# A decoder layer on one core: six modulation sums as high and low halves in one-pass products, and the up projection's rows by two pairs

**Trace summary.** One profiled execution on the slowest core, in us unless ns is written; L12 is line 12 of the kernel. 1 busy time (PEld: TensorE's weight loads), 2 busy tenths in 40 slices (PEclk: granted clock), 3 DMA queues, 4 the chain that ended last, 5 costly groups with the idle time before them and its releaser, 6 DMA issues.

```text
span 1611.0 us, 22795 instructions
## 1 busy us (share of the span) xinstructions
PE 1582.9 (98%) x8317; PEld 1345.9 (84%) x8317; DVE 1170.2 (73%) x1294; ACT 815.8 (51%) x1002; POOL 14.8 (1%) x21
## 2 busy tenths in 40 slices
PE   5999999999999999999999999999999999999998
PEld 4878899987878888888888888888888888888887
DVE  5898666689877688889776666676666666789453
ACT  6445463476667644434345655555455555433332
POOL 0000010000000000000000000000000000000000
PEclk9999999999999999999999999999999999999999
DMA  9999788566757899989984655555655565899663
GB/s 350 337 373 376 254 290 285 192 234 226 277 194 254 276 334 381 338 309 390 321 306 131 196 188 193 190 185 185 194 189 188 182 194 190 332 370 325 206 205 110
DMA packets 197876, 412.79 MB, mean 256 GB/s; under 512 B 16882, under 2 KB 21534, under 8 KB 197294
## 3 DMA queue, kind: packets, MB, share of 16 engines
q1 hardware_dynamic: 190848, 408.02, 73.8%
q10 hardware_dynamic: 6958, 3.83, 1.0%
HBM read 406.28 MB, written 5.26 MB: 255 GB/s over the span
## 4 chain that ended last, share of the span: by engine, by line
PE 92%; DMA 2%; DVE 2%; ACT 2%; issue 1%; SPq 0%; ACTq 0%; DVEq 0%
PE ps L1488 90%; DMA early<-in_w_ada 2%; DVE colacc L1033 1%; ACT w_hi L586 1%; DVE w_lo L982 1%; ACT hr L624 0%; ACT h L935 0%; PE ps L1853 0%; PE ps L1809 0%; PE ps L1742 0%; DVE xr L1395 0%; PE ps L1644 0%; PE ps L1885 0%; DVE acc L993 0%; PE ps L1659 0%
## 5 line engine op out<-in xcount | busy, mean ns | idle before, releaser
L586 ACT ACTIVATE w_hi<-stage 128x1024 fp32r<-128x1024 f32 x528 | 552.1, 1058 | 722.1 <-PE ps L1488 626.8
L982 DVE TENSOR_TENSOR w_lo<-stage,w_hi 128x1024 fp32r<-128x1024 f32 x528 | 639.9, 1222 | 349.1 <-ACT w_hi L586 347.6
L1488 PE MATMUL ps<-h,w_hi 128*128 128x512 f32 x1408 | 336.8, 391 | 1.7 <-ACT w_hi L586 1.5
L1488 PEld LDWEIGHTS ps<-h,w_hi 128*128 128x128 f32 x1408 | 258.4, 188 | 52.9 <-ACT w_hi L586 2.4
L1488 PE MATMUL ps<-w_hi,h_hi 128*128 128x512 f32 x608 | 246.7, 406 | 2.4 <-ACT xnT L613 1.6
L1488 PE MATMUL ps<-w_lo,h_hi 128*128 128x512 f32 x608 | 238.6, 392 | 0.0
L1488 PE MATMUL ps<-w_hi,h_lo 128*128 128x512 f32 x608 | 238.3, 392 | 0.0
L1488 PEld LDWEIGHTS ps<-h,w_lo 128*128 128x128 f32 x1408 | 180.5, 191 | 6.9
L1488 PE MATMUL ps<-h,w_lo 128*128 128x256 f32 x1408 | 182.6, 283 | 0.0
L1488 PEld LDWEIGHTS ps<-w_hi,h_hi 128*128 128x128 f32 x608 | 115.2, 189 | 30.1 <-issue 3.3
L1488 PE MATMUL ps<-w_hi,g_hi 128*128 128x512 f32 x352 | 137.8, 391 | 0.0
(11 more groups left out here) (249 smaller groups left out, 1720.5 us busy)
## 6 DMA issues: line engine op xcount, KB each, us to landing
stage<-in_w_in SPq DMA_DIRECT2D x184, 512.0 KB, 5.0
stage<-in_w_ffn_up SPq DMA_DIRECT2D x176, 512.0 KB, 3.5
ada<-in_w_ada SPq DMA_DIRECT2D x96, 512.0 KB, 6.6
stage<-in_w_ffn_down SPq DMA_DIRECT2D x88, 512.0 KB, 4.8
early<-in_w_ada SPq DMA_DIRECT2D x64, 512.0 KB, 7.1
ada<-in_w_in SPq DMA_DIRECT2D x32, 512.0 KB, 4.8
stage<-in_w_branch_gla SPq DMA_DIRECT2D x32, 512.0 KB, 7.1
stage<-in_w_out SPq DMA_DIRECT2D x32, 512.0 KB, 5.3
```

The costliest lines, as they stand in the source:

```text
L586: act.activation(w_hi[:, u.slot(k)], stage[:, u.slot(k)], ACT.Copy).then_inc(hi_done, 1)
L982: TT(w_lo[:, u.slot(k)], stage[:, u.slot(k)], w_hi[:, u.slot(k)].bitcast(F32), ALU.subtract).then_inc(lo_done, 1)
L1488: return pe.matmul(out, lhsT, rhs, start=start, stop=stop, skip_group_check=True)
```

**Starting point.**

- median of 3 runs: 1615.05 us (1614.66 to 1615.33)
- profiled execution, its own time: 1612.74 us
- its span: 1611.0 us
- TensorE products busy: 1582.9 us, 98%
- VectorE busy: 1170.2 us, 73%
- ScalarE busy: 815.8 us, 51%
- mean granted TensorE clock: 0.995

**Computes.**

```python
mod = silu(c) @ w_ada + b_ada                       # 2048 -> 6 * 2048
shift1, scale1, gate1, shift2, scale2, gate2 = jnp.split(mod, 6, axis=-1)
h = modulate(rms_norm(x, norm1_gain), shift1, scale1)   # h * (1 + scale) + shift
aq, ak, av, gq, gk, gv, gr, glr, ga, gb = jnp.split(h @ w_in, offsets, axis=-1)
y_attn = sliding_window_attention(aq, ak, av, ...)
y_gla = gated_linear_attention(gq, gk, gv, ...)
merged = sigmoid(ga) * (y_attn @ w_branch_attn) + sigmoid(gb) * (y_gla @ w_branch_gla)
x = x + gate1 * (merged @ w_out)
h2 = modulate(rms_norm(x, norm2_gain), shift2, scale2)
x = x + gate2 * conv_ffn(h2, w_ffn_up, ..., w_ffn_down)
```

**Change tried.** For the six groups, ScalarE writes a rounded copy `acc_hi` of `acc`, VectorE the difference `acc_lo`, and `reduce_mod` multiplies both with two columns of rounded ones, in 16 one-pass products. The copy and the subtraction stand at fixed places in the two engines' lists. Ahead of the up projection, the last sum goes before the last transposes, the rstd is taken for each half of the tokens by itself, filler products drop from 2 + 9 to 4, and pairs of rows are formed two at a time.

```diff
+SPLIT_SUMS = (0, 1, 2, 3, 6, 7)
...
-    modp = b4[:, 0:ADA_COLS]
-    modp7 = psum[:, 1, 0:ADA_COLS]
+    modp = b4[:, 0:2 * ADA_COLS:2]
+    modp7 = psum[:, 1, 0:2 * ADA_COLS:2]
...
ScalarE
+            own(act.activation(one[:], ones[:, 0:8], ACT.Copy))
+            def sums_hi(e):
+                act.wait_ge(ada_done, (e + 1) * KT)
+                act.activation(acc_hi[e][:], acc[:], ACT.Copy).then_inc(acc_hi_done, 1)
...
                 if n == 3:
+                    sums_hi(0)
                     exps(0, (u, 9))
...
                 hi(u, 10)
+                if g == 3:
+                    sums_hi(1)
                 hi(u, 11)
...
                 hi(u, 10)
+                if n == GH - 1:
+                    sums_hi(2)
                 hi(u, 11)
...
                 for k in range(AHEAD, 8 + AHEAD):
                     hi(Run(first + 12), k)
+                    if k == AHEAD + 5 and 3 + i in SPLIT_SUMS:
+                        sums_hi(3 + i)
...
+                    if b == 2 and k == AHEAD + 5:
+                        sums_hi(7)
...
-            square_sums(3)
-            act.wait_ge(n2_sum, 1)
-            act.activation(rs2[:], rs2[:], ACT.Sqrt, scale=1.0 / D, bias=eps[:, 0:1]).then_inc(n2_rstd, 1)
+            for t in range(2):
+                square_sum(3, t)
+                act.wait_ge(n2_sum, t + 1)
+                act.activation(rs2[:, t:t + 1], rs2[:, t:t + 1], ACT.Sqrt, scale=1.0 / D, bias=eps[:, 0:1]).then_inc(n2_rstd, 1)
...
VectorE
+            def sums_lo(e):
+                dve.wait_ge(acc_hi_done, SPLIT_SUMS.index(e) + 1)
+                TT(acc_lo[:], acc[:], acc_hi[e][:].bitcast(F32), ALU.subtract).then_inc(acc_lo_done, 1)
...
                 lo(u, 10)
+                if n == 3:
+                    sums_lo(0)
                 lo(u, 11)
...
                 dve.tensor_copy(gv[:, g], ps_tok[:, par]).then_inc(ps_free[par], 1)
+            sums_lo(1)
...
                 lo(u, 11)
+                if n == GH - 1:
+                    sums_lo(2)
...
+                    if k == AHEAD + 5 and 3 + i in SPLIT_SUMS:
+                        sums_lo(3 + i)
...
+                    if b == 2 and k == AHEAD + 5:
+                        sums_lo(7)
...
                     TT(x1[:, 0, cols], gated[:, 0], x1[:, 0, cols], ALU.add).then_inc(x1_half, 1)
+                    dve.wait_ge(x1sq_done, 7)
+                    dve.tensor_reduce(rs2[:, 0:1], ssq[:, 0], AX.X, ALU.add).then_inc(n2_sum, 1)
...
+            def diagonal(t):
+                dve.wait_ge(n2_rstd, t + 1)
+                own(dve.reciprocal(rs2[:, t:t + 1], rs2[:, t:t + 1]))
+                TS(diag2[:, t * P:(t + 1) * P], ident[:], rs2[:, t:t + 1], None, ALU.mult).then_inc(diag2_done, 1)
+
+            diagonal(0)
             dve.wait_ge(x1sq_done, 8)
-            dve.tensor_reduce(rs2[:], ssq[:], AX.X, ALU.add).then_inc(n2_sum, 1)
-            dve.wait_ge(n2_rstd, 1)
-            own(dve.reciprocal(rs2[:], rs2[:]))
-            for t in range(2):
-                f = TS(diag2[:, t * P:(t + 1) * P], ident[:], rs2[:, t:t + 1], None, ALU.mult)
-            f.then_inc(diag2_done, 1)
+            dve.tensor_reduce(rs2[:, 1:2], ssq[:, 1], AX.X, ALU.add).then_inc(n2_sum, 1)
+            diagonal(1)
...
             h2_lo_of(1)
+            h2_f(2)
+            h2_f(3)
+            h2_lo_of(2)
             lo(Run(U_WOUT + 24), 6 + AHEAD)
-            h2_f(2)
-            h2_lo_of(2)
+            h2_lo_of(3)
             lo(Run(U_WOUT + 24), 7 + AHEAD)
-            h2_f(3)
-            h2_lo_of(3)
-            for pair in range(4, 8):
+            for pair in (4, 6):
                 h2_f(pair)
+                h2_f(pair + 1)
                 h2_lo_of(pair)
+                h2_lo_of(pair + 1)
                 lo(Run(U_UP), pair)
+                lo(Run(U_UP), pair + 1)
...
TensorE
             def reduce_mod(e, dst=b4):
-                pe.wait_ge(ada_done, (e + 1) * KT)
+                pe.wait_ge(acc_lo_done, SPLIT_SUMS.index(e) + 1)
                 if e:
                     pe.wait_ge(mod_ready, e)
                 for j in range(ADA_COLS):
-                    f = mm(dst[:, j:j + 1], acc[:, j * P:(j + 1) * P], ones[:, 0:1], True, True)
+                    cols = slice(j * P, (j + 1) * P)
+                    mm(dst[:, 2 * j:2 * j + 2], acc_hi[e][:, cols], one[:, 0:2], j == 0)
+                    f = mm(dst[:, 2 * j:2 * j + 2], acc_lo[:, cols], one[:, 0:2], False, True)
                 f.then_inc(mod_red, 1)
...
             x1_turn(2)
-            keep_busy(b7, 2)
-            x1_turn(3)
             pe.wait_ge(ps_free[0], 16)
             reduce_mod(7, psum[:, 1])
-            pe.wait_ge(diag2_done, 1)
-            mm(rs_b, ones[:], diag2[:], True, True).then_inc(rs_row, 1)
-            keep_busy(b7, 9)
+            x1_turn(3)
+            for t in range(2):
+                tok = slice(t * P, (t + 1) * P)
+                pe.wait_ge(diag2_done, t + 1)
+                f = mm(rs_b[:, tok], ones[:], diag2[:, tok], True, True)
+            f.then_inc(rs_row, 1)
+            keep_busy(b7, 4)
```

More of the change, by code:

```diff
@@ L247, in layer @@
     acc = sb("acc", 200, [P, ADA_W])
+    acc_lo = sb("acc_lo", 200, [P, ADA_W], F32R)
+    acc_hi = {e: sb(f"acc_hi{e}", at_kb, [P, ADA_W], F32R)
+              for e, at_kb in zip(SPLIT_SUMS, (126, 117, 104, 112, 96, 96))}
     colacc = sb("colacc", 200, [P, 2, NB])
@@ L270, in layer @@
     mod = small("mod", 4, 120, [P, 96])
+    one = sb("one", 205 + (2 * P + 120) * 4 / KB, [P, 8], F32R)
     ga_col = mod[:, 16:32]
@@ L311, in layer @@
         ada_done = sem("ada_done")
+        acc_hi_done, acc_lo_done = sem("acc_hi_done"), sem("acc_lo_done")
         mod_red = sem("mod_red")
@@ L898, in _, with square_sum @@
                     hi(Run(first + 12), k)
+                    if k == AHEAD + 5 and 3 + i in SPLIT_SUMS:
+                        sums_hi(3 + i)
+            def square_sum(b, t):
+                if b == 3 and t == 0:
+                    act.wait_ge(x1_half, 1)
+                else:
+                    act.wait_ge(x1_done, b + 1)
+                act.activation(sq_junk[:], x1[:, t, b * NB:(b + 1) * NB], ACT.Square, accum_out=ssq[:, t, b:b + 1]).then_inc(x1sq_done, 1)
+                act.wait_ge(x1sq_done, 2 * b + t + 1)
             def square_sums(b):
                 for t in range(2):
[L902 to L907, removed]
+                    square_sum(b, t)
             def x1_turned(b):
```

**Estimate beforehand.** TensorE, busy 98% of the span and working in order, was taken as the bound. Waits of 10.3 us less 4.0 us of gains made 6.3 us slower: 1621.0 us, range 1613.5 to 1626.5.

**After the run.** The kernel now needs 1.0% more time.

The changed kernel takes 1632.0 us (median of 4 runs, 1630.4 to 1634.1) against 1615.0 us before: a ratio of 1.0105, 95% interval 1.0092 to 1.0118, so 17 us slower. The prediction said slower, 1621.0 us, with a range up to 1626.5.

A forecast was written before the change was run, and what follows sets the result against it.

The forecast's parts named there:

- The waits: At the first three sums, TensorE waits for VectorE's acc_lo: 3.8, 2 and 4.5 us, together 10.3 us lost.
- the rule on used slots: Before the third sum, ScalarE may write lo 11's high half only once TensorE finished the stage's last unit; wait 4.5 us.
- a clock that falls in the waits would add to the loss: At TensorE's waits for acc_lo, a falling clock was said to add to the loss; no size given.
- The one-pass form: In the six sums, 16 passes of 1.98 us become 16 one-pass products, 0.3 us less each, 1.8 in all.
- The up projection: Ahead of it the sum moves earlier, gaining some 0.8 us; the two-pair order takes 1.4 us of TensorE's idle time.
- the one wait of 1.64 us: TensorE's idle time at 892.20, of which the two-pair order was to take most, 1.4 us.
- The strongest way to the other side: One-pass products take half the time, 6 us for six sums; acc_lo waits under 5 us; ends at 1610; faster 0.12.

**Why the prediction had the direction right and the size wrong.**

The main cause of the slowdown: TensorE stood still three times for the new subtractions, 3.55, 2.47 and 4.13 us, 10.15 in all, and behind each stop it ran for some microseconds at half clock, which cost 12.5 us more. Together 22.6 us; 3 us came back at the up projection. With the three subtractions, and the copy that one of them needs, moved to earlier places in the engines' lists the kernel took 1609.5 us against 1614.6 before (ratio 0.9975, 0.9962 to 0.9989), and in its profile the 22.6 us were gone to the last tenth.

- **The waits were read right.** The prediction gave 3.8, 2 and 4.5 us for the three sums, 10.3 in all, from the order of VectorE's and ScalarE's lists and the rule that a high half waits for TensorE to have used its slot. Measured: 3.55, 2.47 and 4.13, 10.15 in all. That the sum agrees so closely is partly luck, since the errors cancel: the second sum could start at 433.95 in the trace before, which with the prediction's own end of 436.6 makes 2.65 and not 2, and the third at 543.22, not 543.7. At the third it was also ScalarE's new copy, more than the rule on used slots, that held the high half back: TensorE had finished at 559.06, the copy at 559.8. The fourth, fifth and sixth sums wait for nothing, as predicted.
- **The failing step: the clock was left out of the sum.** The prediction had one sentence on it ("a clock that falls in the waits would add to the loss") and put no time to it; its upper end of 1626.5 left room for 5.5 us. It was 12.5 us in the profile. Stretches behind the waits show the granted clock at 0.50, and a product of 512 columns at 0.63 us instead of 0.39. Waits alone are enough for it: the old float32 sums, with nothing added but three waits of 1.3, 1.4 and 5.7 us, took 1630.4 us against 1614.4.
- **The one-pass form gained nothing.** The prediction took 0.3 us off each sum, 1.8 in all. At full clock a sum's 16 products take 1.71 us from the first to what follows, the 16 passes of the float32 form 1.70; with the split sums alone, their subtractions placed early, the kernel took 1614.5 us against 1614.6 (ratio 1.0000, 0.9989 to 1.0011). The 1.98 us that the prediction started from is a merged row of weight loads, which begins 0.22 us ahead of the sum's first product and runs past the start of the product behind (327.00).
- **The up projection was sized nearly right, and its parts were not.** The prediction had 0.8 us ahead of the first up product and 1.4 from forming the rows of h2 by two pairs, 2.2 together. In the changed kernel's trace the first rows started 0.7 us earlier and the up stage was 2.5 us shorter. With that part alone the kernel took 1611.3 us against 1614.6; with the pair order alone 1612.8 against 1614.9, the same 2.5 us in the trace; with the part in front of the first up product alone 1614.7 against 1614.9, which cannot be told from nothing. The order gains more than the one wait of 1.64 us that the prediction looked at (a gap of the weight loads; the products stood 1.22), because delays at the second and third blocks, 0.4 and 0.6 us, go with the 1.5 at the fourth.
- **The strongest way to the other side did not come.** It needed one-pass products of half the time, and they take the same; and it needed waits under 5 us in all, and they were 10.15.

Sum with the sizes from the profile: 10.15 + 12.5 - 3.0 = 19.6 us, against 17.0 in the timed runs, whose interval is 14.9 to 19.1. The profiled execution was the longest of the four, at a mean clock of 0.988 where the others have 0.989 to 0.991, so in those the half clock was probably shorter.

What stays open is what exactly makes the clock fall, and for how long. It fell in the waits of 3.55, 2.47 and 4.13 us, but also behind waits of 1.33 and 0.28 us followed by a sum, and once it did not behind one of 1.38. Behind the same first two waits 8.5 us of clock were missing in the changed kernel's profile and 5.1 in the profile of the version with only the third sum's work moved. It fell with no wait at all when the two-column products of a sum were made twice, 3.6 us in a row. Even the kernel before has it, for instance 0.84 and 0.82 in the two stretches from 285 to 295 us, with TensorE idle for 0.07 us. And it held in one profile when products of 256 columns filled the waits, though the timed runs of that version were no faster.

**What to carry to other kernels.**

When work is split so that a second engine must finish it, place the second engine's share by when the consumer asks, and look at what that engine's list holds in front of it: here the third subtraction, of 1.22 us, stood behind another that started only 1.7 us after the consumer had run dry. Price a new wait on TensorE as the wait and the half clock behind it; in this kernel the second was as large as the first, though not the same from execution to execution, and the fix cost nothing. Take the parts of a change apart before judging it: this one hid a gain of 3 us under a loss of 20, and the version with the subtractions early and the rest of the change in place, 1609.5 us, is faster than either kernel.

**What the runs showed of the hardware.**

- A TensorE that is busy in every microsecond can still lose its clock: with 32 two-column products in a row, at 0.111 us each, and TensorE busy 2.00 of 2.00 us, the granted clock went from 1.00 to 0.50 behind all three doubled sums, and some 4.6 us were lost.
- A small product with weights of its own costs the same in either form: 16 one-pass products of two columns take 1.71 us from the first to the product behind them (0.111 us from one to the next), the 16 passes of eight float32 products of one column 1.70.
- The half clock behind a given wait varies: behind one of 3.55 us 5.1 us of clock were missing in one profile and 3.4 in another, behind one of 2.47 us 3.4 and 1.7. A wait of 0.28 us ahead of 16 small products was followed by a loss of 1.7.
- Filling the waits lowered the loss and did not end it. Behind float32 products of 128 columns the clock held once and fell twice, behind one-pass products of 256 columns it held three times, in one profile of each; but the timed runs were 1625.1 and 1627.3 us, so which filler is the better one is not shown.
